# Moving S5 steps, gate products and the probability scaling of an attention stage

**Profiler page.** The page is one execution under the profiler, slowest core; times in us unless marked ns, Lnnn a source line. Parts: engine busy times, 40 slices in busy tenths (PEclk is TensorE's granted clock), DMA queues, the critical chain, the costliest instruction groups (busy, mean ns, idle before and its releaser), DMA issues. The chain is left out here.

```text
span 2028.9 us, 27901 instructions
## 1 busy us (share of the span) xinstructions
PE 1901.6 (94%) x10670; PEld 1053.5 (52%) x10670; DVE 959.7 (47%) x1999; ACT 521.3 (26%) x1150; POOL 326.3 (16%) x297
## 2 busy tenths in 40 slices
PE   8999989999997999999998888999988899999997
PEld 3334437855543344444333333447745588888443
DVE  5886546733366232323222224713466455454643
ACT  2346751100310233333333232221236100000000
POOL 0554440000025210101000004400013000000000
PEclk9999999999998999999999999999999999999999
DMA  6129934213245999999999999804310122222311
GB/s 243 62 78 236 232 87 162 84 42 127 105 155 194 338 398 399 406 400 392 391 394 384 380 385 383 310 16 156 135 42 1 42 84 84 84 97 89 125 62 41
DMA packets 75743, 396.89 MB, mean 196 GB/s; under 512 B 12306, under 2 KB 12562, under 8 KB 58640
## 3 DMA queue, kind: packets, MB, share of 16 engines
q1 hardware_dynamic: 45936, 303.58, 39.4%
q10 hardware_dynamic: 16880, 58.52, 9.8%
q0 software_dynamic: 12848, 33.74, 4.5%
HBM read 374.66 MB, written 55.09 MB: 212 GB/s over the span
## 5 line engine op out<-in xcount | busy, mean ns | idle before, releaser
L2796 DVE COPY slab<-bank 32x512 f32<-32x512 f32 x124 | 80.8, 688 | 410.0 <-PE bank L1469 410.0
L1088 PE MATMUL bank<-ring,slab 128*128 128x512 f32 (+1 forms) x608 | 255.0, 579 | 6.9 <-DVE slab L2276 3.8
L1461 PE MATMUL bank<-slab 128*32 128x512 f32 x1536 | 227.8, 597 | 25.4 <-DMA ring<-w_exp_down 20.0
L1461 PE MATMUL bank<-ring,slab 128*32 128x512 f32 x1536 | 229.3, 600 | 18.8 <-DMA slab<-w_exp_down 15.7
L1469 PE MATMUL bank<-ring,slab 128*32 128x512 f32 x512 | 227.4, 597 | 0.0
L1469 PE MATMUL bank<-slab 128*32 128x512 f32 x480 | 211.6, 594 | 0.0
L1088 PEld LDWEIGHTS bank<-ring,slab 128*128 128x128 f32 x608 | 115.8, 192 | 139.8 <-issue 131.3
L3192 POOL TENSOR_TENSOR small<-small 128x1 f32<-128x1 f32 (+2 forms) x30 | 27.5, 921 | 821.2 <-DVE small L2273 821.2
L1461 PEld LDWEIGHTS bank<-slab 128*32 128x32 f32 x1536 | 70.7, 110 | 156.4 <-issue 148.4
L1461 PEld LDWEIGHTS bank<-ring,slab 128*32 128x32 f32 x1536 | 72.4, 111 | 149.7 <-issue 149.4
L1088 PE MATMUL bank<-slab,ring 128*128 128x512 f32 (+1 forms) x368 | 148.2, 559 | 1.6 <-ACT slab L1824 0.9
(11 more groups left out here) (346 smaller groups left out, 3069.3 us busy)
## 6 DMA issues: line engine op xcount, KB each, us to landing
ring<-stream SPq DMA_DIRECT2D x177, 512.0 KB, 4.4
slab<-w_exp_gu SPq DMA_DIRECT2D x32, 2048.0 KB, 25.5
ring<-w_exp_gu SPq DMA_DIRECT2D x32, 2048.0 KB, 24.0
ring<-w_exp_down SPq DMA_DIRECT2D x32, 1024.0 KB, 28.5
slab<-w_exp_down SPq DMA_DIRECT2D x32, 1024.0 KB, 27.9
y_rows<-zeros ACTq DMA_DIRECT2D x1, 24960.0 KB, 128.0
y_rows<-slab ACTq DMA_DIRECT2D x64, 384.0 KB, 10.3
gb<-rows ACTq DMA_DIRECT2D x5, 512.0 KB, 5.0
```

The source lines that it names most:

```text
L1088: mm = nc.tensor.matmul(dst, lhs[k], rhs[k], start=(k == 0), stop=(k == len(lhs) - 1))
L1461: mm = nc.tensor.matmul(g_bank[32 * g:32 * g + 32, :], x[:, k, 32 * g:32 * g + 32], w[:, 512 * k:512 * k + 512], start=(k == 0), stop=(k = ...
L2796: i = nc.vector.tensor_copy(ye[b % 2][32:64, 512 * half:512 * half + 512], bank[5 + half][96:128, :])
```

**Starting point.**

| quantity | value |
|---|---|
| time, median of three (lowest to highest) | 2026.09 us (2022.61 to 2030.68) |
| profiled execution: its own time, its span | 2030.68 us, 2028.9 us |
| TensorE (PE) busy | 1901.6 us, 94% of the span |
| VectorE (DVE), ScalarE (ACT), GpSimd (POOL) busy | 959.7, 521.3, 326.3 us |
| mean granted TensorE clock | 0.987 |

**Task.**

```python
def hybrid_mixer(x, ...):                       # x is 512 x 1024, float32
    proj = x @ w_in
    h_q, h_kv, k_rope_raw, u, g_mla, g_s5 = jnp.split(proj, IN_OFFSETS, axis=-1)
    y_mla = mla_branch(h_q, h_kv, k_rope_raw, ...)
    y_s5 = s5_branch(u, ...)
    merged = jax.nn.sigmoid(g_mla) * y_mla + jax.nn.sigmoid(g_s5) * y_s5
    return merged @ w_out

def one_block(args):                            # of the attention, 8 heads, 128 queries at a time
    i, qn, qr = args
    s = (einsum(qn, k_nope) + einsum(qr, k_rope)) * scale
    s = jnp.where(mask[None, None], s, -jnp.inf)
    p = jax.nn.softmax(s, axis=-1)
    return einsum(p, v)                         # then concatenated and @ w_mla_o

# S5: 32 groups x 64 states = 16 tiles of 128 states
bu_r, bu_i = einsum(u, bbar_r), einsum(u, bbar_i)
xr, xi = scan over time of x[t] = a * x[t-1] + bu[t]     # complex a
y = einsum(xr, c_re) - einsum(xi, c_im) + d * u
```

**Modification.** The S5 tiles are laid out anew over the heads. Input pair 7 and output 5 move ahead of the `v` products; head h from 0 to 5 takes input 8+h, head 8 takes 14, and input 15 stands after the first `ym`. Within a head `gm` now comes ahead of `s5_in`. Outputs move one place earlier in the heads (6+h in head h, up to 7), and output 15 stands ahead of the last `ym`. Gate product 7 moves from head 8 to between `ym` 5 and `ym` 6. Scaling of the probabilities by the reciprocal sum moves from ScalarE to VectorE, behind the `pt` copies of the same head. ScalarE's S5 tables follow: those of head 8 stand between the copy of `o` and the copies of `pt`. The last two `s5_core` of VectorE run ahead of `ym` 0 and `ym` 1.

```diff
--- before.py
+++ after.py
@@ -159,8 +159,8 @@
 
 
 
-GM_FIRST = 6
-GM_AT = {**{h: h for h in range(GM_FIRST)}, 8: 7}
+GM_FIRST, GM_LAST = 6, 7
+S5_AT = {**{h: 8 + h for h in range(6)}, 8: 14}
 
 
 def psum_order():
@@ -195,6 +195,8 @@
             s5_out(2 + h // 3)
     for c in range(4):
         add("kn", c, "act")
+    s5_in(7)
+    s5_out(5)
     for t in range(NT):
         add("v", t, "act")
     for h in range(H1 + 2):
@@ -203,21 +205,25 @@
                 add("s", 4 * h + qt, "act")
         if h >= 2:
             add("o", h - 2, "act")
-        if h < H1:
-            s5_in(7 + h)
-        if h in GM_AT:
-            add("gm", GM_AT[h], "act")
+        if h < GM_FIRST:
+            add("gm", h, "act")
+        if h in S5_AT:
+            s5_in(S5_AT[h])
         if 1 <= h <= H1:
             for qt in range(NT):
                 add("pt", 4 * (h - 1) + qt, "act" if qt % 2 else "dve")
-        if h == H1:
+        if h < H1:
+            s5_out(6 + h)
+    for m in range(KD):
+        if m == 6:
+            add("gm", GM_LAST, "act")
+        if m == 7:
+            s5_out(15)
+        add("ym", m, "dve")
+        if m == 0:
             s5_in(15)
-        if h <= H1:
-            s5_out(5 + h)
-    for m in range(KD):
-        add("ym", m, "dve")
-        if m in (1, 4):
-            s5_out(14 + m // 4)
+        if m == 4:
+            s5_out(14)
     for c in range(4):
         add("memT", c, "act")
     for i in range(8):
@@ -325,7 +331,7 @@
 G_UNITS = 3 * KD // 2
 Z_UNITS = 3
 F0 = G_UNITS + Z_UNITS
-SIGS = KD
+SIGS = GM_FIRST + 1
 
 
 def panel_plan():
@@ -336,8 +342,9 @@
     p += [("krope", 0, ("krope", 0)), ("gm", GM_FIRST, ("gm", GM_FIRST))]
     p += [("q", i, ("q", 4 * i + 3)) for i in range(2)]
     p += [("kn", 0, ("kn", 3)), ("v", 0, ("v", 3))]
-    p += [("gm", m, ("gm", m)) for m in GM_AT.values()]
-    p += [("ym", i, ("ym", 2 * i + 1)) for i in range(4)]
+    p += [("gm", m, ("gm", m)) for m in range(GM_FIRST)]
+    p += [("ym", i, ("ym", 2 * i + 1)) for i in range(3)]
+    p += [("gm", GM_LAST, ("gm", GM_LAST)), ("ym", 3, ("ym", 7))]
     for q in range(KD // 2):
         p += [("gs", m, ("unit", 3 * q)) for m in (2 * q, 2 * q + 1)]
         p += [("glu", m, ("unit", 3 * q + 2)) for m in (2 * q, 2 * q + 1)]
@@ -1232,29 +1241,33 @@
                         mm = nc.tensor.matmul(tile("o", g)[r, k * P:T], v_tok[:, k, 64 * g:64 * g + 64],
                                               probsT(g)[:, k, k * P:T], start=(k == 0), stop=(k == NT - 1))
                     close(mm, "o", g)
-                if h < H1:
-                    s5_in(7 + h)
-                if h in GM_AT:
-                    gm(GM_AT[h])
+                if h < GM_FIRST:
+                    gm(h)
+                if h in S5_AT:
+                    s5_in(S5_AT[h])
                 if 1 <= h <= H1:
                     g = h - 1
                     for qt in range(NT):
                         pe.wait_ge(probs_ready, 4 * g + qt + 1)
                         turn("pt", 4 * g + qt, [probs(g, qt)[:, k * P:(k + 1) * P] for k in range(qt + 1)])
-                if h == H1:
-                    s5_in(15)
-                if h <= H1:
-                    s5_out(5 + h)
+                if h < H1:
+                    s5_out(6 + h)
 
 
             for m in range(KD):
+                if m == 6:
+                    gm(GM_LAST)
+                if m == 7:
+                    s5_out(15)
                 if m % 2 == 0:
                     need("ym", m // 2)
                 if m == 0:
                     evac("o", 7)
                 product("ym", m, mcols("ym", m // 2, 4, 4 * (m % 2)), [fm(oT, k) for k in range(4)])
-                if m in (1, 4):
-                    s5_out(14 + m // 4)
+                if m == 0:
+                    s5_in(15)
+                if m == 4:
+                    s5_out(14)
 
             def g_product(n, p, w, x, kn):
                 i = PART[p]
@@ -1848,7 +1861,7 @@
 
             def exp(name, n, m, dst, width, freed):
 
-                act.wait_ge(max_ready, m + 1 + min(m // 4, H1))
+                act.wait_ge(max_ready, m + 1)
                 if freed:
                     full(*freed)
                 nc.scalar.activation(dst, tile(name, n)[:, 0:width], ACT.Exp, bias=nmax[:, m % 4:m % 4 + 1],
@@ -1901,12 +1914,13 @@
                 full("kn", c)
                 nc.scalar.activation(fm(khat, 2 * c)[0:64, :], tile("kn", c)[0:64, :], ACT.Copy)
                 nc.scalar.activation(fm(khat, 2 * c + 1)[0:64, :], tile("kn", c)[64:128, :], ACT.Copy).then_inc(act_evac, 1)
+            s5_tables(7)
             for t in range(NT):
                 copy("v", t, v_tok[:, t, :], tile("v", t)[:, :])
             act.dma_start(scratch["y"][0:CAP * PITCH, :], a["zeros"].broadcast_to([CAP * PITCH, D])).then_inc(y_pad, 16)
             for h in range(H1 + 2):
-                if h <= H1:
-                    s5_tables(7 + h)
+                if h in S5_AT and h < H1:
+                    s5_tables(S5_AT[h])
                 if h < H1:
                     for qt in range(NT):
                         exp("s", 4 * h + qt, 4 * h + qt, probs(h, qt), (qt + 1) * P,
@@ -1915,8 +1929,10 @@
                     g = h - 2
                     r = slice(64 * (g % 2), 64 * (g % 2) + 64)
                     copy("o", g, fm(oT, g // 2)[r, :], tile("o", g)[r, :])
-                if h in GM_AT:
-                    copy("gm", GM_AT[h], gm_home[GM_AT[h]], tile("gm", GM_AT[h])[:, :])
+                if h < GM_FIRST:
+                    copy("gm", h, gm_home[h], tile("gm", h)[:, :])
+                if h == H1:
+                    s5_tables(S5_AT[h])
                 if 1 <= h <= H1:
                     g = h - 1
                     for qt in (1, 3):
@@ -1926,18 +1942,17 @@
                         nc.scalar.activation(probsT(g)[:, 0:qt + 1, qt * P:(qt + 1) * P],
                                              tile("pt", 4 * g + qt)[:, 0:(qt + 1) * P].rearrange("p (k n) -> p k n", n=P),
                                              ACT.Copy).then_inc(act_evac, 1)
-                if h < H1:
-                    act.wait_ge(max_ready, 5 * h + 5)
-                    for qt in range(NT):
-                        nc.scalar.activation(probs(h, qt), probs(h, qt), ACT.Copy, scale=rinv[:, qt:qt + 1]).then_inc(probs_ready, 1)
 
             def gelu(j):
                 act.wait_ge(y_ready, j + 1)
                 nc.scalar.activation(fm(yT, j), fm(yT, j), ACT.Gelu_apprx_tanh).then_inc(gelu_ready, 1)
 
-            act.wait_ge(act_evac, plan.done("gm", KD - 1))
-            for m in range(KD):
+            act.wait_ge(act_evac, plan.done("gm", GM_FIRST - 1))
+            for m in range(GM_FIRST + 1):
                 nc.scalar.activation(fm(merged, m), gm_home[m], ACT.Sigmoid).then_inc(gate_ready, 1)
+            s5_tables(15)
+            full("gm", GM_LAST)
+            nc.scalar.activation(gm_home[GM_LAST], tile("gm", GM_LAST)[:, :], ACT.Sigmoid).then_inc(act_evac, 1)
             for j in range(NT):
                 gelu(j)
 
@@ -2448,6 +2463,7 @@
                     s5_core(4 + h // 3)
                 if h == 4:
                     s5_y(0)
+            s5_core(7)
 
             def softmax_max(name, i, m, width):
 
@@ -2478,28 +2494,28 @@
                 if h < H1:
                     for qt in range(NT):
                         softmax_max("s", 4 * h + qt, 4 * h + qt, (qt + 1) * P)
-                if h < H1:
-                    s5_core(7 + h)
-                    dve.wait_ge(act_evac, plan.done("s", 4 * h + 3))
-                    if h >= 1:
-                        dve.wait_ge(probs_ready, 4 * h)
-                    nc.vector.reciprocal(rinv, rsum).then_inc(max_ready, 1)
+                if h in S5_AT and h < H1:
+                    s5_core(S5_AT[h])
                 if 1 <= h <= H1:
                     g = h - 1
                     for qt in (0, 2):
                         turned("pt", 4 * g + qt, g, qt, (qt + 1) * P, "o" if g >= 2 else None, g - 2)
-                if h == H1:
-                    s5_core(15)
-                if h in (2, 6):
+                if h in (1, 5):
                     s5_y(1 + h // 4)
+                if h < H1:
+                    softmax_scale("s", 4 * h, lambda qt: probs(h, qt))
 
             for m in range(KD):
+                if m < 2:
+                    s5_core(14 + m)
+                if m == 7:
+                    s5_y(3)
                 full("ym", m)
-                dve.wait_ge(gate_ready, m + 1)
+                if m == GM_LAST:
+                    dve.wait_ge(act_evac, plan.done("gm", m))
+                else:
+                    dve.wait_ge(gate_ready, m + 1)
                 tt(fm(merged, m), tile("ym", m)[:, :], fm(merged, m), ALU.mult).then_inc(dve_evac, 1)
-                if m == 4:
-                    dve.wait_ge(gate_ready, GM_FIRST + 1)
-                    s5_y(3)
             dve.wait_ge(dve_evac, plan.done("ym", KD - 1))
```

**After the run.** The edit cost 0.95% of the run time.

The changed kernel took 2046.45 us (median; 2040.02 to 2052.11) against 2025.78 us for the kernel before (2022.61 to 2030.78). The ratio is 1.0095, 95% interval 1.0076 to 1.0114, which is 15.4 to 23.1 us slower. The profiled execution took 2041.39 us, its span is 2039.2 us; that lies low in the changed kernel's range, and the 2030.68 us of the profiled execution before lies high in its own, so the two spans lie closer together than the medians. TensorE's busy time over the span hardly moved (1901.6 to 1902.7 us), VectorE's rose from 959.7 to 988.7 us, and ScalarE's fell from 521.3 to 504.5 us.

What follows compares the result with a forecast made beforehand. The prediction took TensorE to bound the kernel in this stage. Its terms, 12.5 (waits in heads) + 3.5 (last wait) + 3 (clock) - 5.5 (won back) = +13.5 us, gave 2040 us, with 2027 to 2054 us for 8 times in 10.

Steps and rivals of the forecast that it cites:

- the five waits: Fourth score tile of heads 2 to 6: TensorE waits 2.5 us each for VectorE's copy behind `s5_core`, 12.5 us in all.
- The clock: After the new idle stretches: lower granted clock may cost 3 us, an estimate.
- The last heads: End of the stage: less VectorE and ScalarE work wins back 5.5 us, against about 3.5 us of new wait.
- a new wait at the last values product: Stage's end: ScalarE's copies of the last transposes stand behind S5 tables of 4.6 us, costing about 3.5 us.
- Scaling on VectorE: Scaling of the probabilities: falls where TensorE doesn't wait for it; no cost of its own in the sum.
- The other side: Copies come early enough, no per-head wait forms, some 4 us net gain remains, 2022 us; no separate chance given.

**Why the prediction was right, and which step of it missed.**

**The main cause.** The kernel is slower by 15.4 to 23.1 us because TensorE takes the S5 input of a head behind its gate product instead of ahead of it. The changed kernel with nothing but that order put back took 2026.6 us, ratio 1.0004 (0.9989 to 1.002) to the kernel before. The kernel before with nothing but that order changed took 2050.2 us (1.0099). The changed kernel itself took 2046.5 us (1.0095).

**How it acts.** The fourth score tile of a head uses the PSUM bank of the first transposed tile of two heads back, and VectorE copies that tile out only after `s5_core`, which starts when the S5 input is in PSUM. The copy comes some 9 us after the input began. The gate product, 7 us of TensorE work, used to stand between the input and that score tile and covered this time; now it stands ahead of both. The prediction put the remaining work at 7.0 us and the wait at 2.5 us in heads 2 to 6, 12.5 us in all. The trace shows the five waits there, 2.53, 2.23 and three times 2.24 us, 11.5 us in all, each ended by VectorE's copy. With the copies moved ahead of the scans, TensorE's order being unchanged, all five were gone and the kernel took 2037.8 us (1.0048).

**The clock: a term that was probably too small.** The prediction gave 3 us to lower clock after the new idle time, an estimate. In the profiled execution that looks about right. From head 1's fourth score tile to head 6's the time grew from 84.9 to 100.7 us, by 15.7 us. The waits are 11.5 us of it and one stretch at the lower clock is 1.6 us (a distance of 21.7 us between score tiles where the others have 20.1). The rest is small amounts around each wait: 20.1 us between score tiles is 2.7 us more than before, with 2.2 us of wait in it. But the profiled execution has the highest granted clock among those recorded (0.986, 2041.4 us); those at 0.981 took 2045 to 2052 us. The mean granted clock is 0.982 over 21 executions of the changed kernel and 0.986 over 18 of the kernel before. A line through the 21 executions gives 1.4 us for 0.001 of clock, so these 0.004 are worth some 6 us, and 8 us if the time follows the clock one for one. Both are estimates. By them the usual execution lost 6 to 8 us to lower clock, where the forecast has 3 us; in which stretches, no trace shows.

**The last heads: the step that missed.** The prediction took 5.5 us for won-back idle time and clock and added 3.5 us for a new wait at the last values product, where ScalarE's copies stand behind its S5 tables: a net gain of 2 us. The new wait came at 3.1 us. ScalarE's late copies alone account for 2.8 us of it. VectorE's PSUM reads of S5 tile 14, released by the same late ScalarE tables, ended it 0.3 us later, because the product waits for a count of VectorE's reads in which these come ahead of the copies that it needs. The product behind it ran at a lower clock, 4.06 instead of 2.37 us. One wait had been left out: 2.1 us in head 6, where an exponential waits for a maximum that stands behind four scaling operations on VectorE. With the scaling alone back on ScalarE that wait was gone and the kernel took 2043.9 us (1.0068), too close to the changed kernel's 2046.5 us to be told apart by time. Together the new waits and clock loss used up what the last heads gave back: from head 6's fourth score tile to the stage's end the changed kernel has a net difference of -0.1 us to the kernel before once the work moved elsewhere is counted, not -2 us. Idle time there was some 5 us before and is some 5 us now, in other places.

**Scaling on VectorE.** The prediction said that it falls where TensorE doesn't wait for it. That holds for heads 1 to 6: their distance is 100.7 us with it on VectorE and 100.6 us with it on ScalarE. It fails at the transposes behind head 6's score tiles, where there is no gate product to cover it.

**The sum.** 13.5 us were forecast, and the stage, from head 0's fourth score tile to the S5 gate products, grew by 15.4 us in the trace. The forecast of 2040 us is 6.5 us below the 2046.5 us measured, and 2046.5 us is inside the range given. What it fell short by is put down to the 2 us of the last heads and to the clock, whose size for the usual execution is an estimate. The other side, in which the copies come early enough and the time falls to 2022 us, needed VectorE's copy to come within 7 us of the S5 input's start; it comes after 9. With the copies moved ahead of the scans they came after 3.7 us and these waits did go, but the kernel took 2037.8 us, since the last heads got longer.

**What to carry to other kernels.**

When work is moved on the engine that bounds a kernel, look at what the piece being moved releases on the other engines, and count whether the work left behind it still covers their answer: moving an input by 7 us of cover turned a stage without gaps into one that waits 2.3 us per head. In a kernel that rotates PSUM banks the waiting instruction need have nothing to do with the moved one: list who had the bank last and what stands ahead of its reader. Where such a wait appears, either put the input back ahead of the cover or make the reader copy before its long chain, but then follow the next release too: here the second way gave back only half (2037.8 us), since waits of 4.9 us in all stood then in the head without cover, and the clock was lower behind them.

**What the runs showed of the hardware.**

The scaling of a head on VectorE, four operations, costs 1.28 us when GpSimd is idle and 4.05 to 5.45 us when it works through its chain. The first row is of the kernel in which only the S5 input was put ahead of the gate product again, where GpSimd starts only at 214.11 us; the fences are timelines of VectorE alone and of all engines.

```profile
212.38 1.28 DVE L2288 TENSOR_SCALAR work<-work,small 128x128 f32<-128x128 f32 x4
```

In the changed kernel, in the same place of a head, behind the copies of its transposed tiles, with GpSimd's chain under way:

```profile
201.42 4.78 DVE L2288 TENSOR_SCALAR work<-work,small 128x128 f32<-128x128 f32 x4
...
201.96 1.27 POOL L3241 TENSOR_TENSOR s5x<-s5x,slab 128x512 f32<-128x512 f32 x1
```

GpSimd's operations keep their 1.27 us or take up to 1.45 us, and VectorE's take nearly all of the delay, so that each of its scalings lasts about as long as one GpSimd operation (median 1348 ns over the stage). The Trainium skill, "SBUF — State Buffer", section "SBUF: two separate sides", says that the port pair which the two engines share is an exclusive lock, held for a whole instruction by a GpSimd operation or by a VectorE operation in a 2-port mode or with two SBUF inputs, whichever starts first, and that the other is blocked fully; the trace agrees, with 4.78 against 1.28 us, if the scaling runs in such a mode, which the trace doesn't name. In the kernel before, ScalarE's scaling of the same tiles takes 1.90 to 1.92 us in every head, so the engine that is faster alone was the slower one beside GpSimd's work.

The granted clock after a wait is not fixed by its length. The wait of 3.12 us ahead of the last values product is the same in four traces, and so are the instructions of TensorE just before it. The product behind it took 4.06 us in the changed kernel, 4.53 us with the copies ahead of the scans, 4.53 us with the S5 input ahead of the gate product and 3.89 us with the scaling on ScalarE, where 2.37 us is its time at 2.4 GHz. The eight matmuls that follow took 3.67 us in the first and last of these and 5.45 and 5.43 us in the other two. The four waits of 2.24 us at score tiles in the changed kernel (one of them 2.23 us) left the clock up three times and brought it down once. It also fell where TensorE had hardly waited: in the kernel with the copies ahead of the scans, at transposes behind a wait of 0.15 us (1.78 us for seven, where seven took 1.08 us in head 6 of the changed kernel), with 0.91 granted from 170 to 190 us. What decides it, these traces don't show.
